# Final norm scale of the last block and the sample taken tile by tile, output landings awaited at the very end

## The chip, the cores and the metric

The kernel runs on all eight cores of one Trainium2 chip, each core on its own share of the data, with no exchange between them. A core has a matrix engine (TensorE, PE), a vector engine (VectorE, DVE), an activation engine (ScalarE, ACT), a general engine (GpSimd, POOL) and a queue engine (SyncE, SP); each works through its own list of instructions and waits on semaphores for the others. The metric is the device time of the slowest core in microseconds.

## What is computed

One inference step of one hybrid decoder layer, over prompts (8 sequences of 2048 rows) and over decode samples (128 sequences of 4 rows). The last part is what this case touches: an MLP with a residual, and the final RMSNorm, whose result is the output y.

```python
def _rmsnorm(x, g, eps=NORM_EPS):
    xf = x.astype(jnp.float32)
    var = jnp.mean(jnp.square(xf), axis=-1, keepdims=True)
    return (xf * lax.rsqrt(var + eps) * g.astype(jnp.float32)).astype(x.dtype)

def _layer(x, ...):
    ...                                   # HGRN2 branch, RWKV-7 branch, gates, projection
    h2 = _rmsnorm(x, norm_mlp_g)
    x = x + jnp.square(jax.nn.relu(h2 @ w_up)) @ w_down
    return x, h[:, -1, :], s_a_new, s_b_new

def _trunk(...):
    ...
    y = _rmsnorm(x, norm_final_g)         # D_MODEL = 1024 columns
```

The other outputs are the new states of both branches and the last normalised rows.

## The kernel before

Each core takes one prompt sequence and 16 of the samples. The prompt is cut into four blocks of 512 rows (groups 0 to 3, `NBLK = 4`), a block into four tiles of 128 rows; the samples are group 4 (`SAMPLE`), one tile of 64 rows. The order of every engine's instructions is written out by hand with Python generators: each engine has a generator for the branches and one for the dense part (`pe_dense`, `act_dense`, `dve_dense`), and every `yield` in them ends a step. `later_periods` (L236) runs the dense part of a block beside the branches of the next. At the end it runs the dense parts of block 3 and of the sample with `together` (L180), which takes one step of the first and one of the second in turn, on each engine alike. So the instructions of both alternate on a queue, and what stands behind the last `yield` of the block comes between the sample's steps or after them.

The down projection is made twice (`q` 0 and 1, each over half of the 4096 hidden columns), each time for two halves of 512 output columns and for the tiles in order. TensorE makes 16 matmuls for a tile (L1255), split in two steps; for the sample too. VectorE adds the PSUM result to the tile in `xres` (L1935, "xr5"). The three PSUM banks of a group are used in turn. In the last pass (`q` = 1, `half` = 1) the tile is then complete, and ScalarE squares its 1024 columns and sums them into one column of `small` (L1596, "rs5_sum"; it writes the unused squares to `junk5`). Behind all tiles of a group ScalarE makes rstd as exp(-0.5 ln(mean + eps)) in two instructions over all columns (L1599, L1600, "rstd5"). VectorE waits for it once and then scales tile by tile with rstd and the norm's gain, in place (L1939, "yo"). GpSimd has a wait for "yo" of each tile and a DMA of the tile to y (L722 and L724 in `pool_y_out`), 512 KB for a prompt tile and 256 KB for the sample. These DMAs stand on GpSimd's queue; SyncE's carries only weights by then. `pool_y_out` ends with waits for landings: for block 3 those of its four tiles ("o_y0" to "o_y3", L729), for the sample its own. The function for block 3 is called ahead of that for the sample. GpSimd's program ends with waits for the landings of the ten state outputs (L688), and the block of all engines ends with a DRAIN and a barrier (L273).

Of the kernel before, what the change touches and what calls it, by code (L numbers as in the profile page):

```python
# [12 lines left out]
ALU = mybir.AluOpType  # L13
# [114 lines left out]
class Sems:  # L128
# [32 lines left out]
    def on(self, name, *key):  # L161
        if self.known is None:
            return self.of(name), 1
        return self.of(name), self.known[name, key]
# [89 lines left out]
def build_nc(known):  # L254
# [18 lines left out]
    with contextlib.ExitStack() as st:  # L273
# [371 lines left out]
        def pool(e):  # L645
            e.dma_start(out=cst[:], in_=cst_d).then_inc(*land("cst"))
            for i in range(4):
                e.wait_ge(*on(f"xfirst{i}"))
            for p in range(NX):
                w = 8 * X_COLS[p][1]  # L650
                e.dma_start(out=first[p][:, 0:w], in_=wx[p, :, 0:w]).then_inc(*land(f"first{p}", 0, p))
                if p == 3:
                    e.dma_start(out=wlora[:], in_=wlora_d).then_inc(*land("wlora"))
                    e.dma_start(out=wgu[:], in_=wgu_d).then_inc(*land("wgu"))
            for b in range(NBLK):
                if b:
                    pool_res_in(e, GR[b - 1])
                if b == 1:
                    for p in range(YSLOTS, NY):
                        pool_y_cast(e, p)  # L660
                if b == 3:
                    e.wait_ge(*on("hf", 15))
                    e.dma_start(out=sh_p, in_=N.hf[127:128, :]).then_inc(*land("o_shp"))
                if b == 0:
                    e.wait_ge(*on("v_mm", 0, 3))
                    e.wait_ge(*on("kept3"))
                    e.dma_start(out=HB[SAMPLE].csts, in_=csts_d).then_inc(*land("csts_h"))
                    pool_y_cast(e, 2)
                    pool_y_cast(e, 3)
                    after_hgrn(e, GR[SAMPLE])  # L670
                    e.dma_start(out=RB[SAMPLE].csts, in_=csts_d).then_inc(*land("csts_r"))
                    pool_y_cast(e, 0)
                if b + 1 < NBLK:
                    pool_norm_in(e, GR[b + 1])
                if b == 0:
                    pool_y_cast(e, 1)
                if b:
                    pool_y_out(e, GR[b - 1])
            e.wait_ge(*on("Sh", 31))
            e.dma_start(out=hg_p.rearrange("h k v -> k h v"), in_=Sh[:]).then_inc(*land("o_hgp"))  # L680
            e.wait_ge(*on("wkp_sb"))
            e.dma_start(out=wk_p.rearrange("h i k -> i h k"), in_=RB[0].ysq[0][0:64, :].rearrange("p (h k) -> p h k", h=8)).then_inc(*land("o_wkp"))
            pool_res_in(e, GR[NBLK - 1])
            e.wait_ge(*on("oTb", NBLK - 1, 3))
            e.dma_start(out=YS.xres[0:64, 0, :], in_=xs).then_inc(*land("xres_s", SAMPLE))
            pool_y_out(e, GR[NBLK - 1])
            pool_y_out(e, GR[SAMPLE])
            for name in ("o_shp", "o_shs", "o_hgs0", "o_hgs1", "o_wks0", "o_wks1", "o_wks2", "o_wks3", "o_wkp", "o_hgp"):  # L688
                e.wait_ge(*on(name))

# [28 lines left out]
        def pool_y_out(e, g):  # L719
            X = YS.xres if g.is_s else Y.xres  # L720
            for i, t in enumerate(g.tiles):
                e.wait_ge(*on("yo", g.id, i))  # L722
                dst = y_s if g.is_s else y_p[t * 128:(t + 1) * 128, :]
                e.dma_start(out=dst, in_=X[0:g.rows, i, :]).then_inc(*land(f"o_y{i}" + "s" * g.is_s, g.id))  # L724
            if g.is_s:
                e.wait_ge(*on("o_y0s", g.id))
            if g.id == NBLK - 1:
                for i in range(4):
                    e.wait_ge(*on(f"o_y{i}", g.id))  # L729

# [818 lines left out]
        def act_dense(e, g):  # L1551
            b, n, r = g.id, g.n, g.rows
            T, M = range(len(g.tiles)), YS if g.is_s else Y
            bank = itertools.islice(itertools.cycle(M.banks), 32, None)
            if b == 0:
                for q in range(4):
                    e.wait_ge(*on(f"o_wks{q}"))
            for dj in range(8):
                for s in range(2):
                    if dj >= gates_ahead(g):  # L1560
                        if dj >= 2:
                            e.wait_ge(*on("mT", b, dj - 2))
                        act_gate(e, g, dj, s)
                    yield
            c3, r3, c5, r5 = M.small
            for half in range(2):
                for i in tile_steps(g):
                    if i is not None:
                        next(bank)
                        if half:  # L1570
                            e.activation(M.junk3[i][0:r, :], M.xres[0:r, i, :], AF.Square, accum_out=small[0:r, c3 + i:c3 + i + 1])._wait_ge(*on("xr3", b, 1, i)).then_inc(*inc("rs3_sum", b, i))
                    yield
            rstd = small[0:r, r3:r3 + len(T)]
            e.activation(rstd, small[0:r, c3:c3 + len(T)], AF.Ln, bias=NORM_EPS, scale=1.0 / D)._wait_ge(*on("rs3_sum", b, len(T) - 1)).then_inc(*inc("rs3_ln", b))
            e.activation(rstd, rstd, AF.Exp, bias=0.0, scale=-0.5)._wait_ge(*on("rs3_ln", b)).then_inc(*inc("rstd3", b))
            for _ in range(3):
                yield
            for i in tile_steps(g):
                if i is not None:
                    e.copy(hT_of(g)[:, :, i * 128:i * 128 + r], psb[next(bank)].rearrange("p (k c) -> p k c", k=8)[:, :, 0:r])._wait_ge(*on("h3_tr", b, i)).then_inc(*inc("hT3", b, i))  # L1580
                yield
            for q in range(2):
                for s in range(16 * q, 16 * q + 16):
                    if s >= 2:
                        e.wait_ge(*on("aT", b, s - 2))
                    e.activation(M.rl[s % 2][:, 0:n], pst[next(bank)][:, 0:n], AF.Relu)._wait_ge(*on("up_mm", b, s)).then_inc(*inc("rl", b, s))  # L1586
                    yield
                for half in range(2):
                    for i in tile_steps(g):
                        if i is not None:  # L1590
                            next(bank)
                        yield
                        if q and half and i is not None:
                            if i == 3:
                                e.wait_ge(*on("rs5_sum", b, 0))
                            e.activation(M.junk5[i][0:r, :], M.xres[0:r, i, :], AF.Square, accum_out=small[0:r, c5 + i:c5 + i + 1])._wait_ge(*on("xr5", b, 1, 1, i)).then_inc(*inc("rs5_sum", b, i))  # L1596
                        yield
            rstd = small[0:r, r5:r5 + len(T)]
            e.activation(rstd, small[0:r, c5:c5 + len(T)], AF.Ln, bias=NORM_EPS, scale=1.0 / D)._wait_ge(*on("rs5_sum", b, len(T) - 1)).then_inc(*inc("rs5_ln", b))  # L1599
            e.activation(rstd, rstd, AF.Exp, bias=0.0, scale=-0.5)._wait_ge(*on("rs5_ln", b)).then_inc(*inc("rstd5", b))  # L1600

        def act(e):
            e.activation(pv[:, LB:LB + 4], pv[:, LB:LB + 4], AF.Exp, bias=0.0, scale=1.0)._wait_ge(*on("lb_dve.sub")).then_inc(*inc("lb_exp"))
# [285 lines left out]
        def dve_dense(e, g):  # L1889
            b, n, r = g.id, g.n, g.rows  # L1890
            T, M = range(len(g.tiles)), YS if g.is_s else Y
            bank = itertools.islice(itertools.cycle(M.banks), 32, None)
            _, r3, _, r5 = M.small
            for dj in range(8):
                for s in range(2):
                    t = gate_at(g, dj, s)
# [21 lines left out]
            for q in range(2):  # L1918
# [7 lines left out]
                for half in range(2):  # L1926
                    for i in tile_steps(g):
                        if i is None:
                            yield
                            yield  # L1930
                            continue
                        x = M.xres[0:r, i, half * 512:(half + 1) * 512]
                        yield
                        e.wait_ge(*(on("xr5", b, 0, half, i) if q else on("xr3", b, half, i)))
                        e.tensor_tensor(x, x, pst[next(bank)][0:r, :], ALU.add)._wait_ge(*on("dn_mm", b, q, half, i)).then_inc(*inc("xr5", b, q, half, i))  # L1935
                        yield
            e.wait_ge(*on("rstd5", b))
            for i in T:
                e.scalar_tensor_tensor(M.xres[0:r, i, :], M.xres[0:r, i, :], small[0:r, r5 + i:r5 + i + 1], pbc[0:r, PB_GFIN:PB_GFIN + D], ALU.mult, ALU.mult).then_inc(*inc("yo", b, i))  # L1939

        def dve(e):
            L = slice(LB, LB + 4)
# [84 lines left out]
```

## Time and profile before

| what | us |
| --- | --- |
| median of three runs | 1802.52 |
| the three runs | 1793.31, 1802.52, 1803.02 |
| the profiled execution | 1800.87 |
| its span, slowest core (core 7) | 1799.3 |
| its span, fastest core (core 3) | 1776.9 |
| busy in the span: PE, DVE, ACT, POOL | 1469.7, 843.8, 742.4, 47.5 |
| last matmul of core 7 ends | 1775.8 |

The span runs from the first to the last instruction of a core. Busy shares are averages over the whole span. For the end of a program the timeline says more: it lists instructions in order of their start, with the idle time of their engine ahead of them and the engine whose work ended it. In all rows below, PE, DVE, ACT and POOL stand for the engines as above, a `q` behind one for its sequencer, and L is the line of the kernel.

### The profile page before, as it was taken

What the parts mean: (1) busy time and instruction counts of PE and PEld (TensorE: products, weight loads), DVE (VectorE), ACT (ScalarE), POOL (GpSimd) and SP (SyncE); (2) the same over time, 40 slices, a digit from 0 to 9 for tenths busy, and PEclk for the clock granted to TensorE, in tenths of its full rate; (3) what the DMA queues carried; (4) which work ended last, traced back from release to release, by engine and by line L of the source; (5) the groups of instructions that cost most, each with busy time, mean ns of one, the idle gap of its engine ahead of it and who ended that gap; (6) DMA issues with size and microseconds to landing.
All of it is one profiled execution on the core that took longest, in us unless ns stands there. A gap on an engine that the chain in (4) does not pass through costs nothing.

```text
span 1799.3 us, 33538 instructions; the slowest of 8 cores (1776.9 to 1799.3 us)
## 1 busy us (share of the span) xinstructions
PE 1469.7 (82%) x13424; PEld 734.7 (41%) x13424; DVE 843.8 (47%) x1517; ACT 742.4 (41%) x1354; POOL 47.5 (3%) x92
## 2 busy tenths in 40 slices
PE   3677576788979788998887899978876999988994
PEld 2322366643434344434333445333333454344442
DVE  2456752434265734443568444434674343443232
ACT  3635545124356323354665334346473333314021
POOL 1000000000000000010000000010000000100000
PEclk9767655568979899999999999989998999898997
DMA  9955701145983557544322132244212121352231
GB/s 204 194 177 135 197 28 20 25 123 135 208 207 117 123 122 179 153 176 132 115 94 94 48 115 76 95 160 156 103 38 72 71 95 49 129 213 94 94 141 53
DMA packets 60837, 214.15 MB, mean 119 GB/s; under 512 B 20624, under 2 KB 29200, under 8 KB 44176
## 3 DMA queue, kind: packets, MB, share of 16 engines
q1 hardware_dynamic: 44384, 126.19, 20.6%
q0 software_dynamic: 12272, 58.56, 16.0%
q10 hardware_dynamic: 4032, 27.26, 4.5%
q8 instruction: 112, 1.84, 0.4%
q14 instruction: 37, 0.30, 0.1%
HBM read 198.13 MB, written 48.44 MB: 137 GB/s over the span
## 4 chain that ended last, share of the span: by engine, by line
PE 63%; DVE 14%; ACT 12%; issue 7%; DMA 3%; DVEq 0%; SPq 0%; ACTq 0%; POOL 0%; POOLq 0%
PE ps L1255 14%; PE ps L1239 11%; PE ps L766 5%; PE ps L1163 4%; PE ps L880 3%; PE ps L1217 3%; PE ps L1206 2%; PE ps L977 1%; PE ps L1108 1%; PE ps L1054 1%; PE ps L953 1%; PE ps L858 1%; PE ps L849 1%; PE ps L1043 1%; PE ps L965 1%
## 5 line engine op out<-in xcount | busy, mean ns | idle before, releaser
L1239 PE MATMUL ps<-sb_hT,sb_yring 128*128 128x512 bf16 x1024 | 257.8, 398 | 2.9 <-DVE sb_arx L1790 1.8
L1255 PE MATMUL ps<-sb_yring,sb_ary 128*128 128x512 bf16 x1024 | 247.3, 391 | 4.7 <-DVE sb_arx L1790 4.6
L1924 DVE TENSOR_TENSOR sb_ary<-sb_ary 128x512 bf16<-128x512 f32 x128 | 87.9, 688 | 161.1 <-ACT sb_ary L1586 161.1
L1586 ACT ACTIVATE sb_ary<-ps 128x512 f32<-128x512 f32 x128 | 76.0, 596 | 196.9 <-PE ps L1239 196.5
L1255 PEld LDWEIGHTS ps<-sb_yring,sb_ary 128*128 128x128 bf16 x1024 | 95.7, 100 | 121.3 <-issue 23.9
L1239 PEld LDWEIGHTS ps<-sb_hT,sb_yring 128*128 128x128 bf16 x1024 | 94.5, 101 | 118.7 <-issue 31.4
L1163 PE MATMUL ps<-sb_hT,sb_yring 128*128 128x512 bf16 x512 | 128.6, 401 | 7.8 <-DMA sb_yring<-wbf 3.6
L1898 DVE SCALAR_TENSOR_TENSOR sb_ary<-sb_ary,ps 128x512 f32<-128x512 f32 x64 | 43.9, 686 | 157.9 <-PE ps L1206 146.8
L1935 DVE TENSOR_TENSOR sb_ary<-sb_ary,ps 128x512 f32<-128x512 f32 x64 | 43.9, 687 | 139.7 <-PE ps L1255 139.7
L1790 DVE TENSOR_TENSOR sb_arx<-ps,sb_arx 128x512 bf16<-128x512 f32 x80 | 55.0, 687 | 83.0 <-PE ps L977 82.6
L766 PE MATMUL ps<-sb_hT,sb_xring 128*128 128x512 bf16 x352 | 86.0, 390 | 8.1 <-DMA sh_p<-sb_arx 4.1
L880 PE MATMUL ps<-sb_hT,sb_xring 128*128 128x512 bf16 x336 | 82.3, 396 | 5.7 <-DVE sb_arx L1723 5.5
L1454 ACT CAST sb_arx<-ps 128x512 bf16<-128x512 f32 x80 | 46.7, 583 | 95.3 <-PE ps L965 94.9
L1163 PEld LDWEIGHTS ps<-sb_hT,sb_yring 128*128 128x128 bf16 x512 | 51.1, 102 | 72.9 <-issue 23.1
L1206 PE MATMUL ps<-sb_oT,sb_yring 128*128 128x512 bf16 x256 | 68.0, 389 | 9.0 <-ACT sb_ary L1543 9.0
L1217 PE MATMUL ps<-sb_yring,sb_ary 128*128 128x512 bf16 x256 | 62.3, 393 | 3.4 <-DVE sb_ary L1901 3.4
L1543 ACT ACTIVATE sb_ary<-ps 128x512 f32<-128x512 f32 x64 | 38.1, 596 | 65.1 <-PE ps L1163 65.0
L1777 DVE TENSOR_TENSOR sb_arx<-ps,sb_cst 128x512 bf16<-128x512 f32 x64 | 41.4, 685 | 32.0 <-PE ps L953 31.1
L977 PE MATMUL ps<-sb_arx 64*64 64x64 bf16 x1280 | 41.7, 206 | 16.7 <-ACT sb_arx L1454 16.6
L766 PEld LDWEIGHTS ps<-sb_hT,sb_xring 128*128 128x128 bf16 x352 | 34.3, 100 | 49.6 <-issue 12.1
L880 PEld LDWEIGHTS ps<-sb_hT,sb_xring 128*128 128x128 bf16 x336 | 33.0, 102 | 51.0 <-issue 18.5
L953 PE MATMUL ps<-sb_arx 64*64 64x64 bf16 x1280 | 29.7, 210 | 23.4 <-DVE sb_arx L1777 10.7
(414 smaller groups left out, 2466.9 us busy)
## 6 DMA issues: line engine op xcount, KB each, us to landing
sb_yring<-wbf SPq DMA_DIRECT2D x54, 1024.0 KB, 4.9
sb_xring<-wbfx ACTq DMA_DIRECT2D x24, 1024.0 KB, 5.8
sb_yring<-wy POOLq DMA_DIRECT2D x18, 1024.0 KB, 11.5
wbf<-sb_yring SPq DMA_DIRECT2D x18, 1024.0 KB, 5.9
sb_yring<-wbf SPq DMA_DIRECT2D x24, 768.0 KB, 6.0
sb_ary<-xp POOLq DMA_DIRECT2D x16, 512.0 KB, 5.8
y_p<-sb_ary POOLq DMA_DIRECT2D x16, 512.0 KB, 5.0
sb_yring<-wy POOLq DMA_DIRECT2D x8, 768.0 KB, 9.3
```

What stands on the lines that cost most here:

```text
L766: m = e.matmul(pst[K.x[s % 2]][:, 0:n], w[:, k, j * 128:(j + 1) * 128], h[:, k, 0:n], start=k == 0, stop=k == 7)
L880: m = e.matmul(pst[K.x[i % 2]][:, 0:w], W[:, k, c:c + 128], h[:, k, 0:w], start=k == 0, stop=k == 7)
L953: m = e.matmul(P[ci * 64:ci * 64 + 64, oc:oc + 64], x[hs, q, cs], y[hs, q, cs], start=True, stop=True)
L977: m = e.matmul(Q[rs, o], Ln[rs, par, 0, q, :], R[rs, par * 4 + q, :], start=True, stop=True)
L1163: m = e.matmul(pst[bank_at(g, k0)][:, 0:n], W[:, at + k * 128:at + k * 128 + 128], hT_of(g)[:, k, 0:n], start=k == 0, stop=k == 7)
L1206: m = e.matmul(pst[bank_at(g, k0)][:, 0:n], W[:, at + k * 128:at + k * 128 + 128], O[:, 4 * s + k, 0:n], start=k == 0, stop=k == 3)
L1217: m = e.matmul(p, M.mT[:, k, i * 128:i * 128 + r], wo[:, k, :], start=k == 0, stop=k == 7)
L1239: m = e.matmul(p, wu[:, k, (fb % 4) * 128:(fb % 4 + 1) * 128], h[:, k, 0:n], start=k == 0, stop=k == 7)
L1255: m = e.matmul(p, M.aT[:, k, i * 128:i * 128 + r], wd[k // 8][:, k % 8, :], start=k == 0, stop=k == 15)
L1586: e.activation(M.rl[s % 2][:, 0:n], pst[next(bank)][:, 0:n], AF.Relu)._wait_ge(*on("up_mm", b, s)).then_inc(*inc("rl", b, s))
L1790: e.tensor_tensor(Rn[R0].rearrange("p h c -> p (h c)"), P[lev % 2][R0, :], R[R0].rearrange("p h c -> p (h c)"), ALU.add)._wait_ge(*on("inv ...
L1924: e.tensor_tensor(M.aT[:, s % 16, 0:n], rl, rl, ALU.mult)._wait_ge(*on("rl", b, s)).then_inc(*inc("aT", b, s))
```

## The change

For the last prompt block and for the sample (`last = b >= NBLK - 1`), ScalarE makes Ln and Exp of one column right behind each tile's square, and VectorE scales tile i - 1 behind the add of tile i; the last tile of each group is scaled at the end of its generator. `pool_y_out` no longer waits for landings; those waits stand at the end of GpSimd's program, ahead of the ten for the states. Blocks 0 to 2 are as before.

```diff
@@ pool
             pool_y_out(e, GR[NBLK - 1])
             pool_y_out(e, GR[SAMPLE])
+            for i in range(4):
+                e.wait_ge(*on(f"o_y{i}", NBLK - 1))
+            e.wait_ge(*on("o_y0s", SAMPLE))
             for name in ("o_shp", "o_shs", "o_hgs0", "o_hgs1", "o_wks0", "o_wks1", "o_wks2", "o_wks3", "o_wkp", "o_hgp"):
                 e.wait_ge(*on(name))
@@ pool_y_out
                 e.dma_start(out=dst, in_=X[0:g.rows, i, :]).then_inc(*land(f"o_y{i}" + "s" * g.is_s, g.id))
-            if g.is_s:
-                e.wait_ge(*on("o_y0s", g.id))
-            if g.id == NBLK - 1:
-                for i in range(4):
-                    e.wait_ge(*on(f"o_y{i}", g.id))
@@ act_dense
+            last = b >= NBLK - 1
+
+            def rstd5(i, j):
+                rstd = small[0:r, r5 + i:r5 + j]
+                e.activation(rstd, small[0:r, c5 + i:c5 + j], AF.Ln, bias=NORM_EPS, scale=1.0 / D)._wait_ge(*on("rs5_sum", b, j - 1)).then_inc(*inc("rs5_ln", b, j - 1))
+                e.activation(rstd, rstd, AF.Exp, bias=0.0, scale=-0.5)._wait_ge(*on("rs5_ln", b, j - 1)).then_inc(*inc("rstd5", b, j - 1))
...
                             e.activation(M.junk5[i][0:r, :], M.xres[0:r, i, :], AF.Square, accum_out=small[0:r, c5 + i:c5 + i + 1])._wait_ge(*on("xr5", b, 1, 1, i)).then_inc(*inc("rs5_sum", b, i))
+                            if last:
+                                rstd5(i, i + 1)
                         yield
-            rstd = small[0:r, r5:r5 + len(T)]
-            e.activation(rstd, small[0:r, c5:c5 + len(T)], AF.Ln, bias=NORM_EPS, scale=1.0 / D)._wait_ge(*on("rs5_sum", b, len(T) - 1)).then_inc(*inc("rs5_ln", b))
-            e.activation(rstd, rstd, AF.Exp, bias=0.0, scale=-0.5)._wait_ge(*on("rs5_ln", b)).then_inc(*inc("rstd5", b))
+            if not last:
+                rstd5(0, len(T))
@@ dve_dense
+            last = b >= NBLK - 1
+
+            def out(i):
+                e.wait_ge(*on("rstd5", b, i if last else len(T) - 1))
+                e.scalar_tensor_tensor(M.xres[0:r, i, :], M.xres[0:r, i, :], small[0:r, r5 + i:r5 + i + 1], pbc[0:r, PB_GFIN:PB_GFIN + D], ALU.mult, ALU.mult).then_inc(*inc("yo", b, i))
...
                         e.tensor_tensor(x, x, pst[next(bank)][0:r, :], ALU.add)._wait_ge(*on("dn_mm", b, q, half, i)).then_inc(*inc("xr5", b, q, half, i))
+                        if last and q and half and i:
+                            out(i - 1)
                         yield
-            e.wait_ge(*on("rstd5", b))
-            for i in T:
-                e.scalar_tensor_tensor(M.xres[0:r, i, :], M.xres[0:r, i, :], small[0:r, r5 + i:r5 + i + 1], pbc[0:r, PB_GFIN:PB_GFIN + D], ALU.mult, ALU.mult).then_inc(*inc("yo", b, i))
+            for i in T[-1:] if last else T:
+                out(i)
```

The line numbers after the diff are shifted: the add is L1947 in place of L1935, the scaling L1904 in place of L1939, the square L1601, Ln L1568, Exp L1569, the output DMA L727.

**VectorE's last instructions.** `sb_ary` with 128 rows is the prompt's tile, `sb_arx` with 64 rows the sample's; `TENSOR_TENSOR` from `ps` is the add, `SCALAR_TENSOR_TENSOR` the scaling. Before:

```order
L1935 TENSOR_TENSOR sb_ary<-sb_ary,ps 128x512 [waits s_xr5,s_dn_mm] x4
L1935 TENSOR_TENSOR sb_arx<-sb_arx,ps 64x512 [waits s_xr5,s_dn_mm]
L1939 SCALAR_TENSOR_TENSOR sb_ary<-sb_ary,sb_small,sb_pbc 128x1024 [waits s_rs_act]
L1939 SCALAR_TENSOR_TENSOR sb_ary<-sb_ary,sb_small,sb_pbc 128x1024 x3
L1939 SCALAR_TENSOR_TENSOR sb_arx<-sb_arx,sb_small,sb_pbc 64x1024 [waits s_rs_act]
```

And in the changed kernel:

```order
L1947 TENSOR_TENSOR sb_ary<-sb_ary,ps 128x512 [waits s_xr5,s_dn_mm] x2
L1904 SCALAR_TENSOR_TENSOR sb_ary<-sb_ary,sb_small,sb_pbc 128x1024 [waits s_rs_act]
L1947 TENSOR_TENSOR sb_ary<-sb_ary,ps 128x512 [waits s_xr5,s_dn_mm]
L1904 SCALAR_TENSOR_TENSOR sb_ary<-sb_ary,sb_small,sb_pbc 128x1024 [waits s_rs_act]
L1947 TENSOR_TENSOR sb_ary<-sb_ary,ps 128x512 [waits s_xr5,s_dn_mm]
L1904 SCALAR_TENSOR_TENSOR sb_ary<-sb_ary,sb_small,sb_pbc 128x1024 [waits s_rs_act]
L1947 TENSOR_TENSOR sb_arx<-sb_arx,ps 64x512 [waits s_xr5,s_dn_mm]
L1904 SCALAR_TENSOR_TENSOR sb_ary<-sb_ary,sb_small,sb_pbc 128x1024 [waits s_rs_act]
L1904 SCALAR_TENSOR_TENSOR sb_arx<-sb_arx,sb_small,sb_pbc 64x1024 [waits s_rs_act]
```

Three scalings have moved ahead of adds, the third of them ahead of the sample's add, and each has its own wait for ScalarE (`s_rs_act`).

**ScalarE's last instructions.** The first row before is the square of three tiles. Before:

```order
L1596 ACTIVATE sb_ary,sb_small<-sb_ary 128x1024 [waits s_xr5] x3
L1596 ACTIVATE sb_ary,sb_small<-sb_ary 128x1024 [waits s_rs_act,s_xr5]
L1596 ACTIVATE sb_arx,sb_small<-sb_arx 64x1024 [waits s_xr5]
L1599 ACTIVATE sb_small<-sb_small 128x4 [waits s_rs_act]
L1600 ACTIVATE sb_small<-sb_small 128x4 [waits s_rs_act]
L1599 ACTIVATE sb_small<-sb_small 64x1 [waits s_rs_act]
L1600 ACTIVATE sb_small<-sb_small 64x1 [waits s_rs_act]
```

And in the changed kernel, from the third tile on:

```order
L1601 ACTIVATE sb_ary,sb_small<-sb_ary 128x1024 [waits s_xr5]
L1568 ACTIVATE sb_small<-sb_small 128x1 [waits s_rs_act]
L1569 ACTIVATE sb_small<-sb_small 128x1 [waits s_rs_act]
L1601 ACTIVATE sb_ary,sb_small<-sb_ary 128x1024 [waits s_rs_act,s_xr5]
L1568 ACTIVATE sb_small<-sb_small 128x1 [waits s_rs_act]
L1569 ACTIVATE sb_small<-sb_small 128x1 [waits s_rs_act]
L1601 ACTIVATE sb_arx,sb_small<-sb_arx 64x1024 [waits s_xr5]
L1568 ACTIVATE sb_small<-sb_small 64x1 [waits s_rs_act]
L1569 ACTIVATE sb_small<-sb_small 64x1 [waits s_rs_act]
```

The Ln and Exp over four columns are gone, and a pair over one column stands behind each square.

**GpSimd's last instructions**, the loads of the last block and the outputs; `s_o_y0` to `s_o_y3` and `s_o_y0s` count landings of y, `s_yo` the scalings. Before:

```order
L717 DMA sb_ary<-xp 128x1024 [waits s_o_y0,s_o_y1,s_o_y2,s_o_y3]
L717 DMA sb_ary<-xp 128x1024 x3
L685 DMA sb_arx<-xs 64x1024 [waits s_oTb]
L724 DMA y_p<-sb_ary 128x1024 [waits s_yo] x4
L724 DMA y_s<-sb_arx 64x1024 [waits s_o_y0,s_o_y1,s_o_y2,s_o_y3,s_yo]
```

And in the changed kernel:

```order
L720 DMA sb_ary<-xp 128x1024 [waits s_o_y0,s_o_y1,s_o_y2,s_o_y3]
L720 DMA sb_ary<-xp 128x1024 x3
L685 DMA sb_arx<-xs 64x1024 [waits s_oTb]
L727 DMA y_p<-sb_ary 128x1024 [waits s_yo] x4
L727 DMA y_s<-sb_arx 64x1024 [waits s_yo]
```

The DMA of y_s keeps only the wait for its own scaling; the other four have moved behind it.

## Rows read from the trace of the kernel before

**Rows 1.** The page's first line: span of the slowest core.

```profile
span 1799.3 us, 33538 instructions; the slowest of 8 cores (1776.9 to 1799.3 us)
```

**Rows 2.** Spans and mean granted TensorE clock by core.

```profile
core 3: 1776.9 us, clock 0.870
...
core 7: 1799.3 us, clock 0.869
```

**Rows 3.** Timeline, core 7's end: start, us, engine, line, op, out<-in [idle before].

```profile
1762.44 1.06 ACT L1596 ACTIVATE sb_ary<-sb_ary 128x1024 bf16<-128x1024 f32 x1 [21.41 <-DVE sb_ary L1935]
...
1765.17 0.69 DVE L1935 TENSOR_TENSOR sb_ary<-sb_ary,ps 128x512 f32<-128x512 f32 x1 [2.76 <-PE ps L1255]
...
1769.34 1.06 ACT L1596 ACTIVATE sb_ary<-sb_ary 128x1024 bf16<-128x1024 f32 x1 [2.31 <-DVE sb_ary L1935]
...
1773.92 1.91 PE L1255 MATMUL ps<-sb_yring,sb_arx 128*64 128x512 bf16 x8
1774.02 0.69 DVE L1935 TENSOR_TENSOR sb_ary<-sb_ary,ps 128x512 f32<-128x512 f32 x1 [4.72 <-PE ps L1255]
1774.74 1.06 ACT L1596 ACTIVATE sb_ary<-sb_ary 128x1024 bf16<-128x1024 f32 x1 [4.26 <-DVE sb_ary L1935]
...
1775.87 0.68 DVE L1935 TENSOR_TENSOR sb_arx<-sb_arx,ps 64x512 f32<-64x512 f32 x1 [1.16 <-PE ps L1255]
1776.58 1.06 ACT L1596 ACTIVATE sb_arx<-sb_arx 64x1024 bf16<-64x1024 f32 x1 [0.69 <-DVE sb_arx L1935]
1777.54 0.19 ACT L1596 ACTIVATION_READ_ACCUMULATOR sb_arx<-sb_arx 64x1 f32 x1
1777.64 0.19 ACT L1599 ACTIVATE sb_small<-sb_small 128x4 f32<-128x4 f32 x1
1777.86 0.21 ACT L1600 ACTIVATE sb_small<-sb_small 128x4 f32<-128x4 f32 x1
1777.97 0.19 ACT L1599 ACTIVATE sb_small<-sb_small 64x1 f32<-64x1 f32 x1
1778.16 4.87 DVE L1939 SCALAR_TENSOR_TENSOR sb_ary<-sb_ary,sb_small,sb_pbc 128x1024 f32<-128x1024 f32 x4 [1.62 <-ACT sb_small L1599]
...
1782.95 1.27 DVE L1939 SCALAR_TENSOR_TENSOR sb_arx<-sb_arx,sb_small,sb_pbc 64x1024 f32<-64x1024 f32 x1
1783.59 0.53 POOL L724 DMA_DIRECT2D y_p<-sb_ary  x1 [0.66 <-DVE sb_ary L1939]
1788.25 0.54 POOL L724 DMA_DIRECT2D y_s<-sb_arx  x1 [4.13 <-DMA y_p<-sb_ary]
```

**Rows 4.** DMA issues at 1780.0, 1783.6, 1788.2: KB each, us to landing.

```profile
y_p<-sb_ary POOLq DMA_DIRECT2D x1, 512.0 KB, 3.0
...
y_p<-sb_ary POOLq DMA_DIRECT2D x1, 512.0 KB, 4.1
...
y_s<-sb_arx POOLq DMA_DIRECT2D x1, 256.0 KB, 2.9
```

**Rows 5.** Line 273, end of block, cores 7 (two), 0: ns min/median/max, starts.

```profile
L273 DVEq DRAIN  x1: 5745/5745/5745, 1778.5 to 1778.5; - x1
...
L273 POOLq DRAIN  x1: 7251/7251/7251, 1791.8 to 1791.8; - x1
...
L273 POOLq DRAIN  x1: 7251/7251/7251, 1770.4 to 1770.4; - x1
```

**Rows 6.** Line 255, GpSimd's first DRAIN of the program, core 7.

```profile
L255 POOLq DRAIN  x1: 181/181/181, 0.6 to 0.6; - x1
```

**Rows 7.** Timeline of ScalarE in the first 60 us of core 7.

```profile
19.55 0.19 ACT L1278 ACTIVATE sb_small<-sb_small 64x1 f32<-64x1 f32 x1
19.77 0.20 ACT L1279 ACTIVATE sb_small<-sb_small 64x1 f32<-64x1 f32 x1
19.88 1.04 ACT L1275 ACTIVATE sb_arx<-sb_arx 128x1024 bf16<-128x1024 f32 x1
...
32.79 1.28 ACT L1316 ACT_TABLE_LOAD   x1
```

## The prediction

> **What bounds the kernel now.** I read the page's head first: the slowest core, core 7, spans 1799.3 us [rows 1]. The time of that execution is 1800.87 us, so 1.6 us lie outside the span. Then the spans by core [rows 2]: 22 us apart, at nearly one clock, so a core is late for what happened in its 1780 us of matmuls and not for its end. The change touches only the end, so the next view is the timeline of the last 40 us of core 7 [rows 3]. The reader is to see a chain in it that nothing overlaps:
>
> - The last eight matmuls (sample, half 1) start at 1773.92 and run 1.91 us, to 1775.83. VectorE's add of the sample tile starts at 1775.87. TensorE has nothing to do after that.
> - ScalarE squares the sample tile from 1776.58, with the accumulator read until 1777.73. The prompt block's Ln starts at 1777.64, its Exp at 1777.86. The four prompt tiles' squares had been done since about 1775.9 (the last starts at 1774.74, and one takes 1.15 with its sum, as the sample's does), but their Ln stands behind the sample's square on ScalarE's queue.
> - VectorE starts the first scaling at 1778.16; four run 4.87 us, the sample's starts at 1782.95 and takes 1.27, to 1784.22.
> - GpSimd asks for the last y_p at 1783.59, about 0.55 us behind its scaling (1778.16 + 4.87). Then it waits for landings: y_s is asked for only at 1788.25, though its data was ready at 1784.22. The landing that it waits for took 4.1 us [rows 4].
> - y_s lands 2.9 us after its issue, at 1791.15 [rows 4]; GpSimd goes through its other waits, then a DRAIN from 1791.8 takes 7.251 us to 1799.1 [rows 5], and the span is over.
>
> So 23.4 us lie between the last matmul and the end, and two parts of them look removable: scalings that were kept until all squares were in, and a landing wait ahead of y_s. The DRAIN and the last landing are not touched.
>
> **The change part by part.**
>
> *Work moved on ScalarE.* Before: two Ln/Exp pairs behind five squares. Now one pair behind each square, so three pairs more. A pair costs, start of Ln to start of next work, 1777.97 − 1777.64 = 0.33 us [rows 3] and with the wait for its own square's sum perhaps 0.45. ScalarE's squares of tiles 2 and 3 start at 1769.34 and 1774.74, so the pair of tile 2 (about 1770.5 to 1770.95) is hidden in the wait for tile 3, as are those of tiles 0 and 1 in gaps of 2.3 us. The pair of tile 3 runs from 1775.92 to about 1776.4, while the sample's square cannot start before 1776.58. So only the sample's own pair is on the path. Its Ln must now wait for the sum at 1777.73: Ln 1777.76, Exp 0.22 later at 1777.98, and VectorE 0.30 after an Exp's start (1777.86 to 1778.16), at 1778.28.
>
> *Work moved on VectorE.* Scalings of tiles 0, 1 and 2 stand behind the adds of tiles 1, 2 and 3. Each takes 1.27 us, and the next may start 1.20 behind it ((4.87 − 1.27)/3). Tile 1's add starts at 1765.17 and takes 0.69, and one tile follows another every 3.45 us there (squares of tiles 0 and 2 at 1762.44 and 1769.34), so those of tiles 0 and 1 lie in idle time, given that the rstd is there. It is: tile 0's square starts at 1762.44, so sum, Ln and Exp are over by about 1764.1, and its scaling would start at 1765.86; the same distance holds for tile 1. The cover goes only if the pair takes about 1.8 us more than I allow, and the next add is late only beyond 1.5 us more than that. Nobody but ScalarE waits for these adds: of the three PSUM banks in turn, tile 3's had been freed by tile 0's add, and no matmul follows the last tile. The scaling of tile 2 does collide: add of tile 3 1774.02 to 1774.71, scaling from 1774.73, so the sample's add starts at 1774.73 + 1.20 = 1775.93 and not at 1775.87. That is +0.06 us on the path. Tile 3's scaling goes from 1776.64 to 1777.91, under the sample's square, and is out of the way when the sample's rstd comes.
>
> *The tail of VectorE, summed.* The sample's scaling starts at 1778.28 + 0.06 = 1778.34 and ends, 1.27 later, at 1779.61. Before it ended at 1784.22: 4.6 us earlier.
>
> *The landing wait.* GpSimd asks for tile 3 at 1777.91 + 0.55 = 1778.46, for 0.53 us, and is free at 1779.0. y_s is asked for at 1779.61 + 0.57 = 1780.18. Before 1788.25. So the issue is **8.07 us earlier**: 4.6 from the scalings, 3.5 from the wait (4.03 between data ready and issue, less the 0.57 or so that GpSimd takes anyhow).
>
> *What is late next.* y_s lands 2.9 us after its issue on empty queues. Now 512 KB of tile 3 were asked for 1.7 us ahead. The bounds [rows 4]: the first y_p, with nothing ahead, landed after 3.0, the fourth of four asked 1.2 us apart after 4.1. So a queue in front costs 0 to 1.1 us. Three extra transfers at a 1.2 us pace added 1.1 together, about 0.35 each; at 1.7 us distance one adds 0 to 0.35. I take 0.05, near the empty end, since tile 3 asked at 1778.46 would land between 1781.5 and 1782.6 and y_s at 1783.1 anyhow. The landings of all five are then awaited in a row; four are in before y_s. Waits that are already met cost hardly anything, since ten of them fit between 1791.15 and 1791.8; the four moved ones stand ahead of the sample's and are passed while it is still in flight.
>
> *The DRAIN.* No row says what its 7.251 us are made of. The DRAIN of VectorE lasts from 1778.5 to 1784.3, until its own last scaling is over, so a DRAIN waits for its engine's work; GpSimd's began 3 us after its last issue had ended. GpSimd's first DRAIN, ahead of any DMA, took 0.181 [rows 6]. The bounds of a changed DRAIN are therefore 0.2 and, upwards, one more of 7.251 for each transfer asked for without a landing wait between. I take 7.25, the nearest row: it stands behind the same last transfer and its landing.
>
> *Other blocks* keep their one pair and their landing waits, so nothing before 1762 us moves.
>
> Sum: −8.07 + 0.05 = about **−8.0 us**. Span 1799.3 − 8.0 = 1791.3, the execution's time 1792.9; applied to the median, 1802.52 − 8.0 = **1794.5 us**, a ratio of 0.9956. The same tail stands on every core, so the slowest stays the slowest.
>
> **A rule against it.** The row first: at the start of the kernel ScalarE runs Ln at 19.55, Exp at 19.77 and the next Square at 19.88 with no table load between, and in the last block Square is followed by Ln without one; where a load stands, it takes 1.28 us [rows 3, 7]. So a pair between squares costs its 0.33 us and no more. The Trainium skill, page "ScalarE: Activation LUTs", section "Rules for kernel authors", says to group calls by table set and to do all of one set before switching. By that rule, were Square in another set, the sum would lose the loads on the sample's chain. The row decides for no load.
>
> **The rivals.**
>
> 1. *Table loads come back.* The five pairs now lie between squares; were a load of 1.28 us needed at each turn, two (Exp to Square, Square to Ln) would stand on the sample's chain. The first could partly hide in the 0.2 us before the sample's square. Gain 8.0 − 2.4 = 5.6, 1796.9 us. Against it stands what was read there [rows 7]. Chance 3%.
> 2. *y_s gets in behind y_p.* Up to 1.1 us in the queue: gain 6.9, 1795.6 us. For it: four landings that grew from 3.0 to 4.1 us. Against it: 1.7 us between the issues and half the bytes. Chance 7%.
> 3. *The end takes it back.* If the GpSimd DRAIN ends at a time that something else sets, for example work left from all five transfers, the DRAIN grows by what the issue gains. Gain 0, 1802.5 us. For it: its 7.251 us follow no work that the trace shows. Against it: core 0, whose end falls 21 us earlier, has it at the same 7.251 [rows 5], where a time set from outside would scatter. Chance 5%.
> 4. *Slower, by the same DRAIN.* Place: behind the last landing. Mechanism: 7.251 us for each transfer asked for since GpSimd last waited for a landing; before that was y_s alone. With n transfers it gives (n − 1) × 7.25 − 8.0: at n = 2 it is −0.8, from n = 3 it is slower (+6.5, 1809.0 us), at n = 5 it is +21. Against it: the first three transfers will long have landed. Chance 3%.
> 5. *The change does not do what it says*: a landing wait still stands ahead of y_s. Excluded by the order of GpSimd's rows, which has it behind.
>
> **How the numbers follow.** The forecast, a tail shorter by 7.5 to 8.5 us, has 82%; the rivals have 18% as above. About 9.0 us, 0.5% of the time, is what a measurement of this kernel can tell from no change, and the forecast lies just under it. The runs of before lie 9.7 us apart (1793.3 to 1803.0), so that a median of a few runs may err by some 3 us. Of the forecast's 82% I put 31 beyond 9.0 us, 50 between, 1 on the slow side; of rivals 1 to 3 nearly all is within. Faster by over 0.5%: 0.33. Within: 0.63. Slower: 0.04. The range: forecast less the error of a median, 1794.5 − 6.5 = 1788, upward through rivals 2 and 1 with that error, 1801.
>
> **What would show it.** In the profile of after: the pairs of tiles 0 to 2 between squares with no table load; tile 2's scaling ahead of the sample's add, and that add at most 0.1 us behind the last matmul's end plus 0.04; a scaling of the sample about 3.8 us behind the last matmul's end; y_s asked for about 4.35 us behind it (12.4 before); y_s landing 2.9 to 3.3 us later; DRAIN 7.25. The forecast is wrong if the DRAIN has another length, if y_s takes over 4 us to land, or if anything before the last add has moved.

## The result, and the profile of the changed kernel

| | before | changed |
| --- | --- | --- |
| median, us | 1801.36 (5 runs, 1793.31 to 1803.02) | 1788.93 (5 runs, 1786.32 to 1795.12) |
| ratio, first comparison | | 0.995, 95% interval 0.9931 to 0.9969 |
| ratio, repeated (the last experiment below) | | 0.996, 95% interval 0.9933 to 0.9986 |
| span of the slowest core, profiled | 1799.3 (core 7) | 1787.4 (core 6) |
| last matmul's end to end of span, that core | 23.50 | 15.35 |
| the same over all eight cores | 23.43 to 23.66 | 15.35 to 15.42 |

The median moved by 12.4 us, the ratio says 9 us with an interval from 5.6 to 12.4, and the end of the program is 8.15 us shorter on the slowest core. I call that last stretch the tail: from the end of the last matmul (its row's start plus its length) to the end of the span. It varies by 0.07 us between the cores of the changed kernel and by 0.23 before, where whole spans vary by over 20, so it is the measure in what follows. Executions in which the cores of one die took over 1% longer than those of the other, at a lower granted clock (0.84 against 0.87 in one of them), are left out of every median, mean and ratio here. The page's first line, for the length of the span:

```profile
span 1787.4 us, 33556 instructions; the slowest of 8 cores (1761.9 to 1787.4 us)
```

The timeline of the last stretch, core 6 of the changed kernel, in the columns of [rows 3] and to be read against it:

```profile
1759.82 0.20 ACT L1568 ACTIVATE sb_small<-sb_small 128x1 f32<-128x1 f32 x1
1760.06 0.20 ACT L1569 ACTIVATE sb_small<-sb_small 128x1 f32<-128x1 f32 x1
1761.37 0.69 DVE L1947 TENSOR_TENSOR sb_ary<-sb_ary,ps 128x512 f32<-128x512 f32 x1 [2.77 <-PE ps L1253]
1761.98 1.28 DVE L1904 SCALAR_TENSOR_TENSOR sb_ary<-sb_ary,sb_small,sb_pbc 128x1024 f32<-128x1024 f32 x1
...
1763.83 0.57 POOL L727 DMA_DIRECT2D y_p<-sb_ary  x1 [193.51 <-DVE sb_ary L1904]
...
1765.55 1.06 ACT L1601 ACTIVATE sb_ary<-sb_ary 128x1024 bf16<-128x1024 f32 x1 [1.83 <-DVE sb_ary L1947]
...
1766.73 0.20 ACT L1568 ACTIVATE sb_small<-sb_small 128x1 f32<-128x1 f32 x1
1766.96 0.20 ACT L1569 ACTIVATE sb_small<-sb_small 128x1 f32<-128x1 f32 x1
...
1770.12 1.91 PE L1253 MATMUL ps<-sb_yring,sb_arx 128*64 128x512 bf16 x8
1770.23 0.69 DVE L1947 TENSOR_TENSOR sb_ary<-sb_ary,ps 128x512 f32<-128x512 f32 x1 [3.52 <-PE ps L1253]
1770.83 1.28 DVE L1904 SCALAR_TENSOR_TENSOR sb_ary<-sb_ary,sb_small,sb_pbc 128x1024 f32<-128x1024 f32 x1
...
1772.07 0.68 DVE L1947 TENSOR_TENSOR sb_arx<-sb_arx,ps 64x512 f32<-64x512 f32 x1
1772.13 0.20 ACT L1568 ACTIVATE sb_small<-sb_small 128x1 f32<-128x1 f32 x1
1772.37 0.20 ACT L1569 ACTIVATE sb_small<-sb_small 128x1 f32<-128x1 f32 x1
1772.67 0.53 POOL L727 DMA_DIRECT2D y_p<-sb_ary  x1 [4.84 <-DVE sb_ary L1904]
1772.68 1.28 DVE L1904 SCALAR_TENSOR_TENSOR sb_ary<-sb_ary,sb_small,sb_pbc 128x1024 f32<-128x1024 f32 x1
1772.79 1.06 ACT L1601 ACTIVATE sb_arx<-sb_arx 64x1024 bf16<-64x1024 f32 x1 [0.22 <-DVE sb_arx L1947]
1773.75 0.19 ACT L1601 ACTIVATION_READ_ACCUMULATOR sb_arx<-sb_arx 64x1 f32 x1
1773.97 0.20 ACT L1568 ACTIVATE sb_small<-sb_small 64x1 f32<-64x1 f32 x1
1774.20 0.20 ACT L1569 ACTIVATE sb_small<-sb_small 64x1 f32<-64x1 f32 x1
1774.51 1.27 DVE L1904 SCALAR_TENSOR_TENSOR sb_arx<-sb_arx,sb_small,sb_pbc 64x1024 f32<-64x1024 f32 x1 [0.55 <-ACT sb_small L1569]
1774.51 0.53 POOL L727 DMA_DIRECT2D y_p<-sb_ary  x1 [1.31 <-DVE sb_ary L1904]
1776.34 0.55 POOL L727 DMA_DIRECT2D y_s<-sb_arx  x1 [1.30 <-DVE sb_arx L1904]
```

The reader sees the norm of each tile follow its add. Behind tile 2's square (1765.55) Ln and Exp follow at 1766.73 and 1766.96, and the scaling at 1770.83 stands right behind tile 3's add. No table load stands in these rows. The sample's add begins at 1772.07, 0.04 us behind the end of the last matmul (1770.12 + 1.91), its scaling ends at 1775.78, and y_s is asked for at 1776.34, 4.31 us behind the matmul where it was 12.42 before. ScalarE's Ln of the prompt tile no longer stands behind the sample's square; it runs at 1772.13, ahead of it.

How long the transfers took, the last two at 1774.5 and 1776.3, and the DRAINs at the end of the block, as in [rows 4] and [rows 5]:

```profile
y_p<-sb_ary POOLq DMA_DIRECT2D x1, 512.0 KB, 2.9
...
y_s<-sb_arx POOLq DMA_DIRECT2D x1, 256.0 KB, 2.9
```

```profile
L273 DVEq DRAIN  x1: 1289/1289/1289, 1774.5 to 1774.5; - x1
L273 POOLq DRAIN  x1: 7251/7251/7251, 1779.9 to 1779.9; - x1
```

y_s lands 2.9 us after its issue, as before. GpSimd's DRAIN is 7.251 us again, and it begins at 1779.9 in place of 1791.8. VectorE's has shrunk from 5.745 to 1.289 us: only one scaling is left when its sequencer arrives there.

### The profile page after: what moved, and what is told of

Read it like the earlier page. It is cut to its first block, busy times and chain, and to the rows that moved or that the text cites. A ratio compares the mean times of both kernels' runs of the same rounds, so it can differ in the third digit from the quotient of the medians.

```text
span 1787.4 us, 33556 instructions; the slowest of 8 cores (1761.9 to 1787.4 us)
## 1 busy us (share of the span) xinstructions
PE 1474.6 (83%) x13424; PEld 737.9 (41%) x13424; DVE 843.7 (47%) x1517; ACT 743.5 (42%) x1360; POOL 47.5 (3%) x92
## 3 DMA queue, kind: packets, MB, share of 16 engines
q8 instruction: 112, 1.84, 0.4%
## 4 chain that ended last, share of the span: by engine, by line
PE 63%; DVE 14%; ACT 12%; issue 7%; DMA 3%; ACTq 0%; SPq 0%; DVEq 0%; POOL 0%; POOLq 0%
PE ps L1253 14%; PE ps L1237 11%; PE ps L764 5%; PE ps L1161 4%; PE ps L878 4%; PE ps L1215 3%; PE ps L1204 2%; PE ps L975 1%; PE ps L1106 1%; PE ps L951 1%; PE ps L1052 1%; PE ps L856 1%; DMA sb_xring<-wbfx 1%; PE ps L1041 1%; PE ps L847 1%
## 5 line engine op out<-in xcount | busy, mean ns | idle before, releaser
L1947 DVE TENSOR_TENSOR sb_ary<-sb_ary,ps 128x512 f32<-128x512 f32 x64 | 43.9, 687 | 138.4 <-PE ps L1253 138.4
L975 PE MATMUL ps<-sb_arx 64*64 64x64 bf16 x1280 | 42.5, 207 | 17.2 <-ACT sb_arx L1452 17.2
L975 PEld LDWEIGHTS ps<-sb_arx 64*64 64x64 bf16 x1280 | 33.0, 120 | 38.6 <-issue 38.1
```

The lines of the kernel that those rows point to most:

```text
L975: m = e.matmul(Q[rs, o], Ln[rs, par, 0, q, :], R[rs, par * 4 + q, :], start=True, stop=True)
```

## Experiments

Six kernels, and the changed one once more. All are read by the tail of their slowest core. The one with all outputs on SyncE and the repeated one were also timed over several runs; each of the others is read from one run.

### The landing waits alone

```diff
@@ against the kernel before, pool_y_out
-            if g.is_s:
-                e.wait_ge(*on("o_y0s", g.id))
-            if g.id == NBLK - 1:
-                for i in range(4):
-                    e.wait_ge(*on(f"o_y{i}", g.id))
@@ pool, behind pool_y_out(e, GR[SAMPLE])
+            for i in range(4):
+                e.wait_ge(*on(f"o_y{i}", NBLK - 1))
+            e.wait_ge(*on("o_y0s", SAMPLE))
```

> Only the landing waits are moved; the norm is as before (all squares, then one Ln/Exp pair, then five scalings in a row). The measure is the tail, from the end of the last matmul to the end of the span: 23.50 us before, 15.35 after. Theory A (the wait cost what stood between data ready and issue): y_s is asked for about 8.95 us behind the last matmul in place of 12.42, and lands 2.9 us later; tail 20.0 us. Theory B (the wait partly hid a transfer queue: the fourth y_p landed 4.1 us after its issue, at 11.9 us): y_s is also asked for at 8.95 but lands only at 12.4 to 12.8, tail 20.6 to 20.9 us. DRAIN of GpSimd 7.25 in both.

The timeline of this kernel's slowest core, core 0, its last matmuls and last issue, then the issues with their size and time to landing, then the DRAIN:

```profile
1767.84 1.91 PE L1253 MATMUL ps<-sb_yring,sb_arx 128*64 128x512 bf16 x8
...
1777.51 0.53 POOL L727 DMA_DIRECT2D y_p<-sb_ary  x1 [0.66 <-DVE sb_ary L1937]
1778.70 0.54 POOL L727 DMA_DIRECT2D y_s<-sb_arx  x1 [0.66 <-DVE sb_arx L1937]
```

```profile
y_p<-sb_ary POOLq DMA_DIRECT2D x4, 512.0 KB, 3.8
y_s<-sb_arx POOLq DMA_DIRECT2D x1, 256.0 KB, 3.8
```

```profile
L273 POOLq DRAIN  x1: 7251/7251/7251, 1783.2 to 1783.2; - x1
```

The last matmul ends at 1769.75, y_s is asked for 8.95 us later, as both theories said, and it takes 3.8 us to land and not 2.9. The tail is 20.94 us (20.94 to 21.08 on seven cores, 21.53 on one). That is theory B, a little above its range: with five transfers asked for 1.2 us apart the sample's stands in a queue, so 3.47 us earlier at the issue are 2.6 us at the end.

### The norm tile by tile alone

```diff
@@ against the changed kernel: the five waits of pool taken out, and in pool_y_out
+            if g.is_s:
+                e.wait_ge(*on("o_y0s", g.id))
+            if g.id == NBLK - 1:
+                for i in range(4):
+                    e.wait_ge(*on(f"o_y{i}", g.id))
```

> Only the tile-by-tile norm; the waits for the four y_p landings stand ahead of y_s as before. y_p of tile 3 is asked for 2.47 us behind the last matmul and lands 2.9 to 3.1 later, at 5.4 to 5.6; y_s is asked for 0.6 behind that, at 6.0 to 6.2 in place of 4.30 (both parts) and 12.42 (neither). Tail 17.1 us: the scalings alone bring 6.4 of the 8.15 us, and the wait adds 1.7 on top. If the two parts simply added (4.6 and 3.5 as I split them), the tail would be 18.9.

Timeline of its slowest core, core 7, the last matmuls and the last two issues of GpSimd, and its DRAIN:

```profile
1768.52 1.91 PE L1255 MATMUL ps<-sb_yring,sb_arx 128*64 128x512 bf16 x8
...
1772.91 0.53 POOL L724 DMA_DIRECT2D y_p<-sb_ary  x1 [1.31 <-DVE sb_ary L1906]
1776.42 0.54 POOL L724 DMA_DIRECT2D y_s<-sb_arx  x1 [2.98 <-DMA y_p<-sb_ary]
```

```profile
L273 POOLq DRAIN  x1: 7251/7251/7251, 1780.0 to 1780.0; - x1
```

The last matmul ends at 1770.43; y_s is asked for 5.99 behind it and the tail is 17.07 us (17.00 to 17.13 over the cores), as expected. So the two parts do not add as I had split them:

| | tail, us | against before |
| --- | --- | --- |
| before | 23.50 | |
| waits alone | 20.94 | -2.6 |
| tiles alone | 17.07 | -6.4 |
| both | 15.35 | -8.15 |

The scalings alone bring more than the 4.6 us by which they end earlier, since the y_p transfers ahead of the wait start earlier too, and lose their queue: tile 3 is asked for 2.48 us behind the last matmul and not 7.76, and the wait that is left ahead of y_s took 2.98 us where it had been 4.13. Together that is the 6.43 us by which y_s is asked for earlier. What the wait is worth on top is 1.7 us, less than the 2.6 that it brings alone.

### Who awaits the landings

```diff
@@ against the changed kernel: the five waits moved from the end of pool to the end of sp
             e.wait_ge(*on("o_wkp"))
             e.wait_ge(*on("o_hgp"))
+            for i in range(4):
+                e.wait_ge(*on(f"o_y{i}", NBLK - 1))
+            e.wait_ge(*on("o_y0s", SAMPLE))
```

> The changed kernel, with the waits for the last five landings on SyncE's queue in place of GpSimd's. GpSimd still asks for all outputs. Theory A (GpSimd's DRAIN is a fixed 7.25 us from where it begins): it begins at about 5.5 us behind the last matmul in place of 7.9 and ends at 12.7, tail 12.95 us. Theory B (the DRAIN ends a set time after the last landing or waits for it): it is longer by what it begins earlier, 9.6 us, tail 15.35 us as in the changed kernel.

Its slowest core is core 4. Last matmuls, last issue and its time to landing, DRAIN:

```profile
1774.10 1.91 PE L1253 MATMUL ps<-sb_yring,sb_arx 128*64 128x512 bf16 x8
...
1780.32 0.54 POOL L727 DMA_DIRECT2D y_s<-sb_arx  x1 [1.29 <-DVE sb_arx L1904]
```

```profile
y_s<-sb_arx POOLq DMA_DIRECT2D x1, 256.0 KB, 2.9
```

```profile
L273 POOLq DRAIN  x1: 7251/7251/7251, 1780.9 to 1780.9; - x1
```

The last matmul ends at 1776.01. GpSimd's DRAIN begins at 1780.9, right as the issue of y_s is over and 2.3 us before y_s lands (1780.32 + 2.9), and lasts 7.251 us all the same. Tail 12.37 us on every core, 3.0 less than the changed kernel. The DRAIN's length does not hang on the landing; theory A holds, and its size was 0.6 us off, since GpSimd's ten other waits cost nothing visible behind an issue. So the place of a wait on GpSimd's queue decides how much of a fixed cost stays in sight.

### All last outputs on SyncE

```diff
@@ against the changed kernel: pool asks for no y of block 3 and the sample; at the end of sp
+            for g in (GR[NBLK - 1], GR[SAMPLE]):
+                for i, t in enumerate(g.tiles):
+                    e.wait_ge(*on("yo", g.id, i))
+                    dst = y_s if g.is_s else y_p[t * 128:(t + 1) * 128, :]
+                    e.dma_start(out=dst, in_=(YS if g.is_s else Y).xres[0:g.rows, i, :]).then_inc(*land(f"fo_y{i}" + "s" * g.is_s, g.id))
+            for i in range(4):
+                e.wait_ge(*on(f"fo_y{i}", NBLK - 1))
+            e.wait_ge(*on("fo_y0s", SAMPLE))
```

> The changed kernel, with the last five output transfers asked for and awaited by SyncE, so that GpSimd's last transfer is the load of the sample's rows, some 190 us earlier. Theory A (DRAIN is a fixed cost on GpSimd's own queue): it runs hidden, still 7.25 us or shorter, and the end is the landing of y_s: asked for at about 3.9 us behind the last matmul, landing 2 to 3 us later, tail 6.5 to 7.5 us, that is 8 us less than the changed kernel; ratio to the kernel before 0.991. Theory B (the 7.25 us belong to the end of the program whoever asks): tail 13.5 to 14.5 us.

Core 0 is the slowest. Last matmuls and issue, times to landing, and the DRAINs of GpSimd and SyncE:

```profile
1769.91 1.91 PE L1256 MATMUL ps<-sb_yring,sb_arx 128*64 128x512 bf16 x8
...
1775.65 0.54 SPq L627 DMA_DIRECT2D y_s<-sb_arx  x1
```

```profile
y_p<-sb_ary SPq DMA_DIRECT2D x4, 512.0 KB, 2.7
y_s<-sb_arx SPq DMA_DIRECT2D x1, 256.0 KB, 3.0
```

```profile
L273 POOLq DRAIN  x1: 14905/14905/14905, 1568.6 to 1568.6; - x1
...
L273 SPq DRAIN  x1: 7/7/7, 1778.7 to 1778.7; - x1
```

The last matmul ends at 1771.82, the span at 1778.9: a tail of 7.10 us (7.10 to 7.16 over the cores), theory A. GpSimd's DRAIN is made at 1568.6, under the last block's matmuls. The ratio to the kernel before is 0.9881, 95% interval 0.986 to 0.9902, in runs beside it; the medians are 1796.14 us (6 runs) and 1775.94 (3 runs). The tail alone makes 16.4 us, a ratio of 0.9909, just outside the interval; the mean span of the eight cores, over the same runs, is 17.5 us less (standard error 1.3), which holds it. This version beats the kernel before, and by its tail, 8.25 us shorter, the changed one too; those two were not timed beside each other. One thing was not expected: the hidden DRAIN is longer, 14.9 us here and 12.1 to 18.7 on the eight cores.

### y_s alone on SyncE

```diff
@@ against the changed kernel: pool asks for the four y_p only; at the end of sp
+            e.wait_ge(*on("yo", SAMPLE, 0))
+            e.dma_start(out=y_s, in_=YS.xres[0:64, 0, :]).then_inc(*land("o_y0s", SAMPLE))
+            for i in range(4):
+                e.wait_ge(*on(f"o_y{i}", NBLK - 1))
+            e.wait_ge(*on("o_y0s", SAMPLE))
```

> GpSimd asks for the four y_p, SyncE for y_s and awaits all five landings. GpSimd's DRAIN then begins at about 3.05 us behind the last matmul, while VectorE still scales the sample's tile until 3.77. Theory A (7.251 us fixed): it ends at 10.3, tail 10.5 us. Theory B (the DRAIN is stretched by what VectorE does beside it, as the 12 to 19 us of the DRAINs amid VectorE's work in the run with all outputs on SyncE suggest): it lasts 7.9 us or more, tail 11.2 us or more.

Last matmuls of its slowest core, core 4, the issue of y_s, and GpSimd's DRAIN:

```profile
1764.54 1.91 PE L1254 MATMUL ps<-sb_yring,sb_arx 128*64 128x512 bf16 x8
...
1770.30 0.54 SPq L624 DMA_DIRECT2D y_s<-sb_arx  x1
```

```profile
L273 POOLq DRAIN  x1: 7169/7169/7169, 1769.5 to 1769.5; - x1
```

Tail 10.45 us (1764.54 + 1.91 to 1776.91), as theory A says. The DRAIN began at 1769.5, 0.7 us before VectorE's last scaling ended, and lasted 7.169 us. The 0.7 us of VectorE's work beside it have not stretched it, nor have the last two transfers. That is a weak test of theory B and leaves the 12 to 19 us of the hidden DRAINs unexplained. That of core 0 lay in a stretch in which VectorE was busy for 8.6 of 14.9 us and the DMA engines 99% busy at 362 GB/s, as this row of the version with all outputs on SyncE shows (us, busy time and instructions of PE, PEld, DVE, ACT and POOL, clock, DMA share, GB/s):

```profile
1568.60:1583.50 14.90, 11.58 (x119) 6.33 (x120) 8.64 (x23) 1.97 (x8) 0.00 (x0) 0.89 0.99 362
```

Which of the two it was, or whether it was something else, is open.

### Landings of SyncE's transfers awaited by GpSimd

```diff
@@ against the version with all last outputs on SyncE: the five waits moved from sp to pool
+            for i in range(4):
+                e.wait_ge(*on(f"fo_y{i}", NBLK - 1))
+            e.wait_ge(*on("fo_y0s", SAMPLE))
```

> All last outputs asked for by SyncE, but their landings awaited by GpSimd, whose own last transfer lies 190 us back. Theory A (GpSimd's DRAIN costs 7.25 us whenever it is made on idle engines, however old the last transfer): it begins at about 7.0 us and ends at 14.3, tail 14.5 us. Theory B (it costs that only close behind a transfer of GpSimd's own): it lasts 0.2 us, tail 7.3 us.

Core 7 is the slowest; last issue and GpSimd's DRAIN:

```profile
1771.26 1.91 PE L1256 MATMUL ps<-sb_yring,sb_arx 128*64 128x512 bf16 x8
...
1776.99 0.54 SPq L627 DMA_DIRECT2D y_s<-sb_arx  x1
```

```profile
L273 POOLq DRAIN  x1: 6842/6842/6842, 1781.0 to 1781.0; - x1
```

Tail 14.87 us on that core, near theory A: with its last transfer 200 us back, GpSimd still takes 6.842 us for the DRAIN, which begins 7.8 us behind the last matmul and not 7.0. So the cost is not one of a recent transfer.

Moving the issues alone leaves 14.87 us of 15.35, nearly all of it by the shorter DRAIN (0.41 us). Moving the waits alone left 12.37, since the DRAIN still began behind the issue of y_s. Only both together left 7.10. What counts is how early the last issue or wait on GpSimd's queue is over, since its DRAIN starts only then.

The DRAIN's length has a pattern that the expectations overlooked. The page of a profile counts each engine's instructions; here are those of the changed kernel, of y_s alone on SyncE, and of this one:

```profile
PE 1474.6 (83%) x13424; PEld 737.9 (41%) x13424; DVE 843.7 (47%) x1517; ACT 743.5 (42%) x1360; POOL 47.5 (3%) x92
...
PE 1447.2 (81%) x13246; PEld 734.9 (41%) x13424; DVE 844.2 (48%) x1517; ACT 743.7 (42%) x1360; POOL 46.9 (3%) x91
...
PE 1472.6 (82%) x13424; PEld 736.1 (41%) x13424; DVE 844.4 (47%) x1517; ACT 743.7 (42%) x1360; POOL 44.7 (3%) x87
```

Four of GpSimd's instructions (POOL) fill constants, the others are its transfers: 88, 87 and 83 in the whole program. The DRAINs took 7.251, 7.169 and 6.842 us. One transfer fewer made it 0.082 us shorter, five fewer 0.409, that is 0.082 each, although the one was 256 KB and four of the five are 512 KB. It did not depend on the waits: with five fewer on GpSimd's queue it had stayed at 7.251. If the line goes on, 88 transfers make some 7.2 of the 7.251 us; that is an estimate, as no kernel with few transfers was run.

### The changed kernel again

> The changed kernel, unaltered, against the kernel before. Theory A (the tail's 8.15 us are all that the change does; the median's 12.4 us hold 4 us of chance in when the matmuls end): over more runs the ratio comes to 1 - 8.15 / 1800 = 0.9955. Theory B (the change also shortens what stands ahead of the last matmul): the ratio stays at 0.993 to 0.9935, and the last matmul of the mean core ends some 4 us earlier than before.

Its tail was 15.39 us on the slowest core, as in the first profile. The ratio was 0.996, 95% interval 0.9933 to 0.9986, medians 1797.09 and 1791.40 us. The mean span of the eight cores, averaged over the runs that the ratio uses, was 1786.9 us (standard error 0.7, 14 runs) before and 1779.4 (0.7, 10 runs) changed: 7.5 us less, with about 0.9 of error, which holds 8.15. Theory A fits. The interval of the ratio just touches theory B's 0.9933; it is the mean span that speaks against the 12.4 us of the first medians. Theory B's other sign is missing too: the last matmul ended at 1764.5 us in the mean over the eight cores of this profile, and at 1762.7 before.

## Why the prediction held, and where it was off

- **The tail.** Predicted 8.0 us less, measured 8.15 (23.50 to 15.35; the prediction read 23.4 for the first), of which 8.11 come from the earlier issue of y_s. The steps:
- **The sample's add behind tile 2's scaling.** Here a step failed: "the sample's add starts at 1774.73 + 1.20 = 1775.93 and not at 1775.87". It starts 0.04 us behind the last matmul, as before, in the profile at 1772.07. The scaling started at 1770.83, 0.60 us after the start of tile 3's add and not 0.71, since two instructions of VectorE that follow each other overlap by about 0.09 us. With 1.20 us for the scaling the queue was free at 1772.03, as the last matmul ended. From tile 3's add to the sample's it is 1.84 us (1.85 before). The term is zero in place of +0.06.
- **Ln and Exp of the sample on the path.** Predicted 0.03 us behind the sum, 0.22 to Exp, 0.30 to VectorE; measured 1773.94 to 1773.97, then 1774.20, then 1774.51: 0.03, 0.23, 0.31. A pair fits between squares: tile 0's takes 0.44 us from the start of Ln (1759.82) to the end of Exp (1760.26), predicted 0.45.
- **No table load.** The rows of the changed kernel have Square, Ln, Exp and Square again with none between. The Trainium skill, page "ScalarE: Activation LUTs", section "Table sets: the hidden batching unit", says that one table set holds both exp and ln and that cheap functions appear in every set. With Square counted among the cheap ones, such a mix needs no load between, and the trace agrees (an Ln of 0.20 us directly behind the read of the sum, no load of 1.28 us).
- **The issue of y_s.** Predicted 4.35 us behind the last matmul, measured 4.31.
- **The landing.** Predicted 2.95, measured 2.9. Its queue, rival 2, did not stand: the issues were 1.83 us apart. It stands in the kernel with the waits alone, where the issues are 1.2 us apart and y_s takes 3.8 us; so the bound of 1.1 us was a real one at that pace.
- **The DRAIN.** Predicted at its 7.25 us; it was 7.251. Rivals 3 and 4, which had it grow, fall with that and with the kernel in which GpSimd asks and SyncE waits: its length did not change when it began 3 us earlier. The prediction knew no reason for the length and took the nearest row; that this row held fits what the experiments showed later, since both kernels have the same 88 transfers of GpSimd.
- **The split of the gain** was mis-sized: "4.6 from the scalings, 3.5 from the wait". It is right as a cut of one path, but as worths of the two parts the runs show 6.4 and 2.6 alone, and 1.7 for the wait on top of the scalings. The step overlooked that the wait that was removed is itself shortened by the earlier scalings.
- **The median.** 1788.93 lies 5.6 us under the forecast of 1794.5, within the range, but only 0.9 us above its lower end. The range reached down by 6.5 us, though the prediction puts the error of a median at some 3; with 3 it would have ended at 1791.5, above the measured value. That the range held is partly luck. The tail explains 8.15 of the first comparison's 12.4; the profiled slowest core ended its matmuls at 1772.0 in place of 1775.8, which is 3.8 more. The mean over the eight cores of that moment is 1762.7 before and 1761.6 changed, and 1764.5 when the changed kernel ran again. The repeated comparison has 5.7 us between the medians. The rest is therefore put down to chance in a maximum over eight cores that end 20 us apart; no run shows it as an effect of the change. The forecast said no change that can be told apart at 0.5%; the two ratios, 0.995 and 0.996, lie at and inside that bound, and both their intervals exclude 1.

## What to carry to other kernels

Read the end of a program from the last matmul on: work there has no cover, so each microsecond counts in full, on every core, and its stretch can be measured to some tenths of a us where a total cannot. Start each tile's last steps when that tile is ready, and await landings only where the program ends; but the worths of such edits overlap, so run each alone before crediting it. Then look at which engine has the last issue and the last wait: here an engine whose DRAIN takes 7 us had both, and giving the last outputs together with their waits to an idle queue brought as much again as the change itself, while either alone brought 0.5 and 3.0 us.

## What the runs showed of the hardware

- GpSimd's DRAIN at the end of a block took 7.251 us in the changed kernel and in that of before, on all cores, whether it began after the last landing or 2.3 us ahead of it, 7.169 us where one transfer fewer was GpSimd's, and 6.842 us with five fewer and the last of them 200 us back: 0.082 us for each of its 83 to 88 transfers that was taken away. Its first one, before any transfer, took 0.181 [rows 6]. Under the last block's work, with 83 transfers and the DMA engines 99% busy on one core, it took 12 to 19 us. SyncE's took 0.007 in these kernels, but 0.24 to 0.38 where SyncE asks and GpSimd awaits the landings, and SyncE's DRAIN so begins ahead of the last landing. What GpSimd does in that time no row shows.
- Outputs of 512 KB asked for by SyncE landed after 2.6 to 2.7 us (median of four), by GpSimd after 2.9; for the 256 KB of y_s it was 3.0 and 2.9. SyncE asked for y_s 3.82 us behind the last matmul and GpSimd 4.31, but with the waits on GpSimd the DRAIN began no earlier (7.8 and 7.9 us behind it).
- Two VectorE instructions in a row overlap by about 0.09 us, so a scaling of 1.28 us takes 1.20 us of the queue where scalings follow each other and at most 1.24 ahead of the sample's add, and here none of the path.
